# A four-layer trunk in split FP32: the scan's first two quarters prepared earlier, and the MLP's first layer with both input halves in one matmul

## The chip, the cores and the metric

The kernel runs on one core of a Trainium2 chip. The metric is the device time of one execution in microseconds, here the median of three runs. TensorE (PE) does the matrix products, VectorE (DVE) and ScalarE (ACT) the elementwise work, GpSimd (POOL) a few small sums and DMA issues, SyncE (SP) issues the loads of the weights.

## The reference

A trunk of four pre-norm residual layers on 256 tokens of width 1024. The token mixers are latent attention (MLA), block-sparse attention (MoBA), a Mamba-2 scan (SSD) and MLA again; each is followed by a dense MLP of 4096 hidden channels with a squared ReLU.

```python
def sq_relu_mlp(h, w1, w2):
    a = jax.nn.relu(h @ w1)
    return (a * a) @ w2
...
    xbc = jax.nn.silu(causal_depthwise_conv(xbc, conv_w, conv_b))
    xs, bm, cm = jnp.split(xbc, [SSD_INNER, SSD_INNER + SSD_GROUPS * SSD_STATE], axis=-1)
...
    x_dt = chunks(xh * dt[..., None])
    seg = a_cs[:, :, :, None] - a_cs[:, :, None, :]
    decay_in = jnp.exp(jnp.where(tril[None, None, :, :, None, None], seg, NEG_INF))
    cb = jnp.einsum('bclgn,bcsgn->bclsg', cc, bc)
    y_diag = jnp.einsum('bclsg,bclsgr,bcsgrp->bclgrp', cb, decay_in, x_dt)
...
    x = x + m.astype(x.dtype)
    x = x + sq_relu_mlp(rmsnorm(x, norm_mlp[i]), mlp_w1[i], mlp_w2[i]).astype(x.dtype)
```

## The kernel before

Every FP32 operand of a product is split into a high and a low part (FP32R), and a product is three matmuls: high by high, high by low, low by high (`mm3`, L521 to L523). The normalised activations stand in `hhi` and `hlo`, 256 tokens wide for each of 8 blocks of 128 channels. The weights come in units of 128 by 2048 numbers (1 MB), four slots deep: SP loads `raw`, ACT makes `whi` (L494), DVE makes `wlo` (L504), PE uses both. PE, DVE and ACT each run an order written out by hand; they meet at semaphores only. PSUM has four accumulators for the residual (`acc`) and four banks that are handed out round robin to "jobs" by `Jobs.add`. A job's first matmul waits until the bank's last job was read out.

An MLP has 16 chunks of 256 hidden channels. For a chunk PE computes the first layer ("up", `pe_channels`: two blocks of 128 hidden channels, each 8 times three matmuls of 256 columns, 48 in all) into one bank, with the 256 tokens as columns. ACT applies the ReLU (L829), DVE squares (L842), ACT makes the high part (L833), DVE the low part (L845). Then PE adds the chunk's second layer ("down", `pe_out_part`, 24 matmuls of 512 columns, L726, L727 and L730). PE's order is down of chunk c - 2, up of chunk c, so a chunk's elementwise chain has the next chunks' matmuls to run behind. The first two chunks go through `pe_first_channels` instead.

The SSD layer (line `for n in range(10)` in `pe_ssd`, `act_ssd`, `dve_ssd`) first runs ten projections `cv`, with a convolution on ACT and DVE behind each (DVE: six instructions at L1618, then ACT's SiLU at L1496); the last eight fill `xsT`, 256 channels each. Then come four quarters q of eight heads, and a fifth round that finishes the last. For a quarter PE transposes its inputs (job `xT`, L1442), DVE scales them (`xdt`, L1690, which stands under the name `xn`, and L1699), DVE forms differences of cumulated decays in `dec` (`diffs`, 16 instructions at L1631), ACT applies the exponential (`decays`, L1530), DVE multiplies by `cbm` (`decay_cb`, L1639). In a quarter PE also projects the gates `z` (two units of 48 matmuls), and computes the outputs `yd` (L1420) and `yo` (L1463), which ACT (L1570) and DVE (L1731, L1737) collect in `y_sb` (which stands under `junk`). At the next quarter's start PE turns `y_sb` (job `yT`, L1451). `dec` has four buffers, loaded by POOL; a quarter takes two.

Three rules of the hand-written order matter below. Quarter 1's first projection `("z", 2)` is written into the bank that `("xT", 1, 0)` held, so it waits for L1690 of quarter 1. DVE makes the low part of the next weight units in its own queue order, ahead of that L1690. And ACT's splits stand in its queue between the other steps.

Of the kernel before, what the change touches and what calls it, by code (L numbers as in the profile page):

```python
# [14 lines left out]
F32 = mybir.dt.float32  # L15
# [6 lines left out]
P = 128  # L22
SEQ = 256
# [79 lines left out]
def build(nc, A, out, stages):  # L103

    ctx = ExitStack()
    with ctx:
# [16 lines left out]
        hhi = sb("hhi", [P, KD, SEQ], F32R)  # L123
        hlo = sb("hlo", [P, KD, SEQ], F32R)
# [9 lines left out]
        bank = [ctx.enter_context(nc.psum_tensor(f"bank{b}", [P, 512], F32)) for b in range(4)]  # L134
# [22 lines left out]
        ulo_done = sem("ulo_done")  # L157
        out_stored = sem("out_stored")
# [130 lines left out]

        def plan_mlp(L):  # L290
            w1, w2 = A["mlp_w1"][L], A["mlp_w2"][L]
            for c in range(NCH + 1):
                if c < NCH:
                    unit(("up", L, c), KD, CH, cols(w1, c * CH, (c + 1) * CH))
                    jobs.add(("up", L, c), ready=used(("up", L, c)))
                if c >= 1:
                    unit(("down", L, c - 1), 2, DM, rows(w2, (c - 1) * CH, c * CH))
# [90 lines left out]
        def plan_ssd(L):  # L388
            w = A["ssd_w_in"][0]
            dt_col = SSD_IN + SSD_XBC  # L390
            unit("dt", KD, SSD_H, cols(w, dt_col, dt_col + SSD_H))
            jobs.add("dt", ready=used("dt"))
            for n in range(10):
                c = SSD_IN + (SSD_IN + 256 * n if n < 2 else 256 * (n - 2))
                unit(("cv", n), KD, 256, cols(w, c, c + 256))
                jobs.add(("cv", n), ready=used(("cv", n)))
                if n == 0:
                    jobs.add("scol")
                if n == 4:
                    jobs.add("tokv")  # L400
                    jobs.add("cb")
                    jobs.add("Btok")
            for q in range(5):
                if q < 4:
# [392 lines left out]

        def pe_mlp(te, j, L):
# [25 lines left out]
        def act_mlp(act, j, L):  # L824
            for c in range(NCH):
                mlp_splits(act_splits, act, L, c)
                n = mlp_base[L] + c
                ps = job_ready(act, ("up", L, c))
                nc.scalar.activation(relu[:, c % 2, :], ps[:], ACT.Relu).then_inc(freed(("up", L, c)), 1)  # L829
# [7 lines left out]
        def dve_mlp(dve, j, L):  # L837
            for c in range(NCH):
                mlp_splits(dve_splits, dve, L, c)
                n = mlp_base[L] + c  # L840
                job_copied(dve, ("up", L, c))
                nc.vector.tensor_tensor(rsq[:, c % 2, :], relu[:, c % 2, :], relu[:, c % 2, :],  # L842
                                        ALU.mult).then_inc(usq_done, 1)
# [533 lines left out]
        def pe_ssd(te, j, L):  # L1377
# [11 lines left out]

            for n in range(10):  # L1390
                if n:
                    proj(("cv", n))
                if n == 4:
# [40 lines left out]
            for q in range(5):  # L1434


                if q < 4:
                    te.wait_ge(silu_done, 2 + 2 * q + 2)
                    for c in range(T):
                        ps = open_job(te, ("xT", q, c))  # L1440
                        for i in range(4):
                            mm = nc.tensor.transpose(ps[:, i * P:(i + 1) * P], xsT[:, 4 * q + i, tok(c)], ident[:])  # L1442
                        mm.then_inc(ready(("xT", q, c)), 1)
# [35 lines left out]
        def act_ssd(act, j, L):  # L1479
# [13 lines left out]

            def silu(n):
# [31 lines left out]
            def decays(q):  # L1526
                for c in range(T):
                    b = (2 * q + c) % 4
                    act.wait_ge(dec_diff, 2 * q + c + 1)
                    nc.scalar.activation(dec[:, b], dec[:, b], ACT.Exp).then_inc(dec_exp, 1)  # L1530
# [16 lines left out]
            decays(0)  # L1547
            for q in range(5):
# [23 lines left out]
                if q < 3:  # L1572
                    decays(q + 1)
# [3 lines left out]
        def dve_ssd(dve, j, L):  # L1577
# [63 lines left out]

            for n in range(10):
# [10 lines left out]
            job_copied(dve, "cb")  # L1653
# [29 lines left out]
            for q in range(5):  # L1683
                if q < 4:
                    hs = slice(8 * q, 8 * q + 8)
                    if q:
                        dve.wait_ge(dx_done, q)
                    for c in range(T):
                        ps = job_ready(dve, ("xT", q, c))
                        nc.vector.tensor_tensor(xdt[:, c, :].rearrange("p (h d) -> p h d", h=8),  # L1690
                                                ps[:].rearrange("p (h d) -> p h d", h=8),
                                                tokv[:, c, hs].unsqueeze(2).to_broadcast([P, 8, SSD_HD]),
                                                ALU.mult).then_inc(freed(("xT", q, c)), 1)
# [3 lines left out]
                if q < 4:  # L1697
                    job_copied(dve, ("xT", q, 0))
                    nc.vector.tensor_tensor(dxdt.rearrange("p (h d) -> p h d", h=8),  # L1699
                                            xdt[:, 0, :].rearrange("p (h d) -> p h d", h=8),  # L1700
                                            tokv[:, 4, hs].unsqueeze(2).to_broadcast([P, 8, SSD_HD]),
                                            ALU.mult).then_inc(dx_done, 1)
# [22 lines left out]
                if q < 4:  # L1725
                    dve_splits(dve, ("z", 2 * q), AHEAD - 1)
                    dve_splits(dve, ("z", 2 * q + 1), AHEAD - 1)
                    if q < 3:
                        diffs(q + 1)
# [8 lines left out]
                    if q < 3:  # L1738
# [227 lines left out]
```

## Time and profile before

| | us |
|---|---|
| three runs | 1367.45, 1367.55, 1368.42 |
| their median | 1367.55 |
| the profiled execution's own time | 1368.97 |
| its span, first to last instruction | 1367.1 |
| PE busy | 1322.6 (97% of the span) |
| DVE busy | 854.2 (62%) |
| ACT busy | 664.6 (49%) |
| granted TensorE clock, mean | 0.981 |

The four MLPs run from about 168 to 349, 461 to 642, 846 to 1026 and 1179 to 1363 us of the span, the SSD layer from 643 to 842. Matmuls are pipelined: a row's length includes the filling of the array, and the rate at which PE goes on is the distance between the starts of two rows. A bracket at a row's end says how long the engine sat idle before it and what ended that.

### The profile page before, as it was taken

How to read it: one execution, taken by the hardware profiler on the slowest of the kernel's cores; microseconds unless marked ns; L12 is line 12 of the kernel's file. 1: busy time of each engine (PE TensorE's matmuls, PEld its weight loads, DVE VectorE, ACT ScalarE, POOL GpSimd, SP SyncE). 2: the span in 40 equal slices, each digit the busy share in tenths (PEclk: the TensorE clock that was granted, in tenths of full speed). 3: DMA queues.
4: the chain of work that ended last, by engine and by line, in shares of the span. 5: the costliest groups of instructions: out<-in, count | busy, mean ns of one | idle time of the engine just before them, and what ended most of it. 6: DMA issues, size and time to landing. Idle time of an engine off the chain costs nothing.

```text
span 1367.1 us, 20299 instructions
## 1 busy us (share of the span) xinstructions
PE 1322.6 (97%) x8600; PEld 1201.4 (88%) x8600; DVE 854.2 (62%) x1125; ACT 664.6 (49%) x834; POOL 40.3 (3%) x58
## 2 busy tenths in 40 slices
PE   5999999999999999998998999999999999999997
PEld 5888899999899899997997988999988888899996
DVE  4777665554655665555897786655556776665553
ACT  4555454444455554443766554544434555554442
POOL 2000000000000000000101110000000000000000
PEclk9899999999999999999998999999998999999999
DMA  8654285555655475553873444755535243475540
GB/s 246 158 159 137 93 270 192 190 192 157 182 173 181 132 244 185 185 158 104 254 226 105 134 158 133 246 187 188 187 117 180 83 136 121 169 245 185 185 154 31
DMA packets 147834, 231.06 MB, mean 169 GB/s; under 512 B 7651, under 2 KB 116493, under 8 KB 147744
## 3 DMA queue, kind: packets, MB, share of 16 engines
q1 hardware_dynamic: 144896, 221.66, 49.3%
q0 software_dynamic: 2848, 8.10, 2.8%
q8 instruction: 69, 1.13, 0.3%
q14 instruction: 21, 0.17, 0.0%
HBM read 227.08 MB, written 2.65 MB: 168 GB/s over the span
## 4 chain that ended last, share of the span: by engine, by line
PE 88%; DVE 6%; ACT 2%; DMA 2%; issue 1%; POOL 0%; SPq 0%; DVEq 0%; POOLq 0%; ACTq 0%
PE bank L521 16%; PE bank L523 15%; PE bank L522 15%; PE acc L726 11%; PE acc L727 11%; PE acc L730 11%; DVE wlo L504 2%; PE bank L1125 1%; PE bank L897 1%; DMA raw<-in_mla_w_in 1%; PE bank L1131 1%; DMA raw<-in_mla_w_ukv 1%; ACT whi L494 1%; PE bank L882 1%; PE bank L650 1%
## 5 line engine op out<-in xcount | busy, mean ns | idle before, releaser
L504 DVE TENSOR_TENSOR wlo<-raw,whi 128x2048 fp32r<-128x2048 f32 (+1 forms) x209 | 467.7, 2245 | 194.3 <-ACT whi L494 194.3
L494 ACT ACTIVATE whi<-raw 128x2048 fp32r<-128x2048 f32 (+1 forms) x209 | 389.1, 1871 | 92.3 <-PE acc L730 79.1
L521 PE MATMUL bank<-hhi,whi 128*128 128x256 f32 x1448 | 414.8, 286 | 5.3 <-DVE xn L1690 3.2
L522 PE MATMUL bank<-hlo,whi 128*128 128x256 f32 x1448 | 411.5, 284 | 0.0
L523 PE MATMUL bank<-hhi,wlo 128*128 128x256 f32 x1448 | 411.5, 284 | 0.0
L521 PEld LDWEIGHTS bank<-hhi,whi 128*128 128x128 f32 x1448 | 278.7, 192 | 11.0 <-issue 6.9
L522 PEld LDWEIGHTS bank<-hlo,whi 128*128 128x128 f32 x1448 | 278.7, 192 | 3.3 <-issue 1.0
L523 PEld LDWEIGHTS bank<-hhi,wlo 128*128 128x128 f32 x1448 | 278.6, 192 | 0.2
L727 PE MATMUL acc<-wlo,uhi 128*128 128x512 f32 x512 | 200.0, 391 | 0.0
L726 PE MATMUL acc<-whi,uhi 128*128 128x512 f32 x512 | 199.6, 390 | 0.0
L730 PE MATMUL acc<-whi,ulo 128*128 128x512 f32 x512 | 159.1, 389 | 0.0
L829 ACT ACTIVATE relu<-bank 128x512 f32<-128x512 f32 x64 | 38.2, 597 | 205.7 <-PE bank L523 205.7
L842 DVE TENSOR_TENSOR rsq<-relu 128x512 f32<-128x512 f32 x64 | 44.2, 691 | 112.1 <-ACT relu L829 112.1
L730 PEld LDWEIGHTS acc<-whi,ulo 128*128 128x128 f32 x512 | 96.1, 188 | 20.4
L727 PEld LDWEIGHTS acc<-wlo,uhi 128*128 128x128 f32 x512 | 96.3, 188 | 18.1
L726 PEld LDWEIGHTS acc<-whi,uhi 128*128 128x128 f32 x512 | 96.4, 188 | 18.1
L845 DVE TENSOR_TENSOR ulo<-rsq,uhi 128x512 fp32r<-128x512 f32 x64 | 44.3, 693 | 50.5 <-ACT uhi L833 50.5
L833 ACT ACTIVATE uhi<-rsq 128x512 fp32r<-128x512 f32 x64 | 40.5, 632 | 72.0 <-DVE rsq L842 63.2
L726 PE MATMUL acc<-whi,ohi 128*128 128x512 f32 x160 | 65.2, 408 | 0.8 <-DVE wlo L504 0.8
L727 PE MATMUL acc<-wlo,ohi 128*128 128x512 f32 x160 | 62.6, 391 | 0.0
L521 PE MATMUL bank<-whi,hhi 128*128 128x256 f32 (+1 forms) x160 | 48.4, 303 | 10.5 <-DVE wlo L504 6.7
L549 ACT ACTIVATE hhi<-bank 128x512 fp32r<-128x512 f32 x32 | 18.4, 597 | 73.5 <-PE bank L650 73.4
(214 smaller groups left out, 1633.2 us busy)
## 6 DMA issues: line engine op xcount, KB each, us to landing
raw<-in_mlp_w SPq DMA_DIRECT2D x128, 1024.0 KB, 5.3
raw<-in_ssd_w_in SPq DMA_DIRECT2D x18, 1024.0 KB, 6.0
raw<-in_mla_w_o SPq DMA_DIRECT2D x16, 1024.0 KB, 5.1
raw<-in_mla_w_ukv SPq DMA_DIRECT2D x8, 1024.0 KB, 6.4
raw<-in_moba_w_qkv SPq DMA_DIRECT2D x16, 512.0 KB, 7.4
raw<-in_ssd_w_out SPq DMA_DIRECT2D x8, 1024.0 KB, 5.0
raw<-in_mla_w_uq SPq DMA_DIRECT2D x8, 768.0 KB, 8.8
raw<-in_mla_w_in SPq DMA_DIRECT2D x4, 1024.0 KB, 7.8
```

The lines of the kernel that those rows point to most:

```text
L494: nc.scalar.activation(whi[:, s, :e], raw[:, s, :e], ACT.Copy).then_inc(w_hi_done[s], 1)
L504: nc.vector.tensor_tensor(wlo[:, s, :e], raw[:, s, :e], whi[:, s, :e].bitcast(F32), ALU.subtract).then_inc(w_split[s], 1)
L521: nc.tensor.matmul(ps, lhs[0], rhs[0], start=start, stop=False)
L522: nc.tensor.matmul(ps, lhs[0], rhs[1], start=False, stop=False)
L523: return nc.tensor.matmul(ps, lhs[1], rhs[0], start=False, stop=stop)
L726: nc.tensor.matmul(acc[t][half][:], lh, wh[:, k, n], start=begin and k == 0, stop=False)
L727: nc.tensor.matmul(acc[t][half][:], lh, wl[:, k, n], start=False, stop=False)
L730: mm = nc.tensor.matmul(acc[t][half][:], ll, wh[:, k, n], start=False, stop=end and k == 1)
L829: nc.scalar.activation(relu[:, c % 2, :], ps[:], ACT.Relu).then_inc(freed(("up", L, c)), 1)
L833: nc.scalar.activation(uhi[:, c % 2].rearrange("p a b -> p (a b)"), rsq[:, c % 2, :], ACT.Copy).then_inc(uhi_done, 1)
L842: nc.vector.tensor_tensor(rsq[:, c % 2, :], relu[:, c % 2, :], relu[:, c % 2, :], ALU.mult).then_inc(usq_done, 1)
L845: nc.vector.tensor_tensor(ulo[:, c % 2].rearrange("p a b -> p (a b)"), rsq[:, c % 2, :], uhi[:, c % 2].rearrange("p a b -> p (a b)").bitca ...
```

## The change

There are two parts.

**The MLP's first layer.** `hhi` and `hlo` become two halves of one tile `hsplit`, so that for a channel block the high and the low part lie behind each other, 512 columns. For chunks 2 to 15 of each MLP, `pe_up` streams both by the weights' high part in one matmul of 512 columns (L821 of the new kernel) and adds the weights' low part by the high input in a second one of 256 columns (L823). A block of 128 hidden channels now takes a whole bank, a chunk two of them, with the sum in two halves. ACT copies the right halves to SBUF (in place of the ReLU), DVE adds the left halves, and a second DVE pass does ReLU and square in one. The first two chunks stay as they were.

**The scan.** Quarter 0's transposes move from behind the last projection to behind `("cv", 7)`. On DVE the differences of quarter 0 move behind convolution 5, the scaled inputs behind convolution 7, the product with `cbm` behind convolution 8; on ACT the exponentials of quarter 0 move behind SiLU 6. Quarter 1's differences, exponentials and products, which stood in quarter 0 behind the split of `("z", 3)` and around the collection of `y_sb`, move to quarter 0's start, ahead of `("z", 1)`'s SiLU and ahead of L1731.

```diff
+        hsplit = sb("hsplit", [P, KD, 2, SEQ], F32R)
+        hhi, hlo = hsplit[:, :, 0, :], hsplit[:, :, 1, :]
...
+        def pe_up(te, L, c):
+            key = ("up", L, c)
+            w = hi_lo(key)
+            for m in range(2):
+                n = slice(m * P, (m + 1) * P)
+                ps = open_job(te, key + (m,))
+                for k in range(KD):
+                    nc.tensor.matmul(ps, w[0][:, k, n], hsplit[:, k].rearrange("p a n -> p (a n)"),
+                                     start=k == 0, stop=False)
+                    mm = nc.tensor.matmul(ps[:, 0:SEQ], w[1][:, k, n], hhi[:, k, :], start=False, stop=k == KD - 1)
+            mm.then_inc(used(key)[0], 1)
...
-                pe_channels(te, open_job(te, ("up", L, c)), ("up", L, c), CH)
+                pe_up(te, L, c)
...
+                    nc.scalar.activation(relu[:, c % 2].rearrange("p (m n) -> p m n", m=2),
+                                         banks[:, b:b + 2, SEQ:2 * SEQ], ACT.Copy).then_inc(up_low_out, 1)
...
+                    nc.vector.tensor_tensor(r, banks[:, b:b + 2, 0:SEQ], r, ALU.add).then_inc(up_added, 1)
+                    job_copied(dve, ("up", L, c, 0))
+                    nc.vector.scalar_tensor_tensor(out=rsq[:, c % 2, :], in0=relu[:, c % 2, :], scalar=0.0,
+                                                   in1=relu[:, c % 2, :], op0=ALU.max, op1=ALU.mult).then_inc(usq_done, 1)
...
+                if n == 7:
+                    turn_inputs(0)
...
+                if n == 7:
+                    decays(0)
...
+                        if n == 1:
+                            decays(1)
...
+                if n == 5:
+                    diffs(0)
+                if n == 7:
+                    scaled_inputs(0)
+                    state_inputs(0)
+                if n == 8:
+                    job_copied(dve, "cb")
+                    decay_cb(0, 0)
+                    decay_cb(0, 1)
...
                 if q == 0:
-                    diffs(0)
-                    decay_cb(0, 0)
-                    decay_cb(0, 1)
+                    diffs(1)
...
-                    if q < 3:
+                    if q == 0:
+                        decay_cb(1, 0)
+                        decay_cb(1, 1)
+                    elif q < 3:
                         diffs(q + 1)
```

**PE in an MLP**, from the end of a chunk's second layer into the next chunk's first layer. Before:

```order
L726 MATMUL acc<-whi,uhi 128x512
L727 MATMUL acc<-wlo,uhi 128x512
L730 MATMUL acc<-whi,ulo 128x512 x2
L521 MATMUL bank<-hhi,whi 128x256
L522 MATMUL bank<-hlo,whi 128x256
L523 MATMUL bank<-hhi,wlo 128x256
```

and in the changed kernel:

```order
L741 MATMUL acc<-wlo,uhi 128x512
L740 MATMUL acc<-whi,uhi 128x512
L741 MATMUL acc<-wlo,uhi 128x512
L744 MATMUL acc<-whi,ulo 128x512 x2
L821 MATMUL bank<-hsplit,whi 128x512
L823 MATMUL bank<-hsplit,wlo 128x256
```

Two matmuls of 256 columns became one of 512. Over the program PE has 896 matmuls fewer (four MLPs, 14 chunks, 16 each).

**DVE from the last convolution to quarter 1's scaled inputs.** L504 is a weight split, L1618 a convolution, L1690 and L1699 the scaled inputs, L1631 the differences, L1639 the product with `cbm`, L1731 and L1737 the collection of `y_sb`. Before:

```order
L1618 SCALAR_TENSOR_TENSOR cacc<-cvin,scol,cacc 128x256 x6
L1690 TENSOR_TENSOR xn<-bank,tokv 128x512 x2
L1699 TENSOR_TENSOR xn<-xn,tokv 128x512
L1631 TENSOR_SCALAR dec<-dec,tokv 128x128 x16
L1639 TENSOR_TENSOR dec<-dec,cbm 128x1024 x2
L504 TENSOR_TENSOR wlo<-raw,whi 128x2048
L1631 TENSOR_SCALAR dec<-dec,tokv 128x128 x16
L1731 TENSOR_TENSOR junk<-bank,tokv 128x512
L1737 TENSOR_TENSOR junk<-bank,junk 128x512
L1639 TENSOR_TENSOR dec<-dec,cbm 128x1024 x2
L504 TENSOR_TENSOR wlo<-raw,whi 128x2048
L1690 TENSOR_TENSOR xn<-bank,tokv 128x512 x2
```

In the changed kernel the same steps have the lines L518, L1669, L1699, L1706, L1682, L1690, L1799 and L1805. From convolution 5 to convolution 7 and what follows it:

```order
L1669 SCALAR_TENSOR_TENSOR cacc<-cvin,scol,cacc 128x256 x6
L1682 TENSOR_SCALAR dec<-dec,tokv 128x128 x16
L518 TENSOR_TENSOR wlo<-raw,whi 128x2048
L1669 SCALAR_TENSOR_TENSOR cacc<-cvin,scol,cacc 128x256 x6
L518 TENSOR_TENSOR wlo<-raw,whi 128x2048
L1669 SCALAR_TENSOR_TENSOR cacc<-cvin,scol,cacc 128x256 x6
L1699 TENSOR_TENSOR xn<-bank,tokv 128x512 x2
L1706 TENSOR_TENSOR xn<-xn,tokv 128x512
```

and on from there, through convolutions 8 and 9 to quarter 1's scaled inputs:

```order
L518 TENSOR_TENSOR wlo<-raw,whi 128x2048
L1669 SCALAR_TENSOR_TENSOR cacc<-cvin,scol,cacc 128x256 x6
L1690 TENSOR_TENSOR dec<-dec,cbm 128x1024 x2
L518 TENSOR_TENSOR wlo<-raw,whi 128x2048
L1669 SCALAR_TENSOR_TENSOR cacc<-cvin,scol,cacc 128x256 x6
L1682 TENSOR_SCALAR dec<-dec,tokv 128x128 x16
L518 TENSOR_TENSOR wlo<-raw,whi 128x2048
L1690 TENSOR_TENSOR dec<-dec,cbm 128x1024 x2
L1799 TENSOR_TENSOR junk<-bank,tokv 128x512
L1805 TENSOR_TENSOR junk<-bank,junk 128x512
L518 TENSOR_TENSOR wlo<-raw,whi 128x2048
L1699 TENSOR_TENSOR xn<-bank,tokv 128x512 x2
```

Between the last convolution and quarter 1's scaled inputs there were two sets of differences and products; now there is one. The other set, and quarter 0's scaled inputs, stand among the convolutions.

**ACT from the last two SiLUs of the convolution to the end of quarter 0.** `xsT` is the SiLU of the convolution, `dec` the exponentials, `sz` the gates' SiLU, `xn` the copy of the state, `junk` the copy of `yd`, `whi` a weight split. Before:

```order
L1496 ACTIVATE xsT<-cacc 128x512 x2
L1530 ACT_TABLE_LOAD
L1530 ACTIVATE dec<-dec 128x1024 x2
L1564 ACT_TABLE_LOAD
L1564 ACTIVATE sz<-bank 128x512
L1568 ACTIVATE xn<-bank 128x512
L494 ACTIVATE whi<-raw 128x2048
L1564 ACTIVATE sz<-bank 128x512
L1570 ACTIVATE junk<-bank 128x512
L494 ACTIVATE whi<-raw 128x2048
L1530 ACT_TABLE_LOAD
L1530 ACTIVATE dec<-dec 128x1024 x2
```

and in the changed kernel:

```order
L1550 ACTIVATE xsT<-cacc 128x512 x2
L1615 ACTIVATE sz<-bank 128x512
L1619 ACTIVATE xn<-bank 128x512
L508 ACTIVATE whi<-raw 128x2048
L1546 ACT_TABLE_LOAD
L1546 ACTIVATE dec<-dec 128x1024 x2
L1615 ACT_TABLE_LOAD
L1615 ACTIVATE sz<-bank 128x512
L1621 ACTIVATE junk<-bank 128x512
L508 ACTIVATE whi<-raw 128x2048
```

Quarter 0's exponentials left this place; quarter 1's stand now ahead of the second gate's SiLU, with a table load on either side.

## Rows read from the trace of the kernel before

**Rows 1.** The page, busy time of each engine over the span.

```profile
PE 1322.6 (97%) x8600; PEld 1201.4 (88%) x8600; DVE 854.2 (62%) x1125; ACT 664.6 (49%) x834; POOL 40.3 (3%) x58
```

**Rows 2.** Timeline of PE in the first MLP: start us, us, engine, line, operation.

```profile
299.01 0.28 PE L521 MATMUL bank<-hhi,whi 128*128 128x256 f32 x1
...
304.77 0.40 PE L726 MATMUL acc<-whi,uhi 128*128 128x512 f32 x1
...
306.15 0.39 PE L726 MATMUL acc<-whi,uhi 128*128 128x512 f32 x1
...
310.24 0.28 PE L521 MATMUL bank<-hhi,whi 128*128 128x256 f32 x1
```

**Rows 3.** Timeline of DVE, then ACT, at the first MLP's last chunk.

```profile
336.54 0.69 DVE L842 TENSOR_TENSOR rsq<-relu 128x512 f32<-128x512 f32 x1 [3.01 <-ACT relu L829]
339.38 0.69 DVE L845 TENSOR_TENSOR ulo<-rsq,uhi 128x512 fp32r<-128x512 f32 x1 [2.15 <-ACT uhi L833]
...
335.91 0.60 ACT L829 ACTIVATE relu<-bank 128x512 f32<-128x512 f32 x1 [4.71 <-PE bank L523]
338.71 0.63 ACT L833 ACTIVATE uhi<-rsq 128x512 fp32r<-128x512 f32 x1 [2.21 <-PE acc L730]
```

**Rows 4.** Timeline of PE from quarter 0's outputs to quarter 1's second projection.

```profile
730.41 1.90 PE L1420 MATMUL bank<-xn,dec 128*128 128x64 f32 x16
732.14 1.04 PE L1442 MATMUL bank<-ident,xsT 128*128 128x128 f32 x8
736.29 1.94 PE L1451 MATMUL bank<-ident,junk 128*128 128x128 f32 x8 [3.10 <-DVE junk L1737]
741.41 0.55 PE L521 MATMUL bank<-hhi,whi 128*128 128x256 f32 x1 [3.17 <-DVE xn L1690]
...
749.25 1.02 PE L1458 MATMUL bank<-xn,Btok 128*128 128x512 f32 x2
```

**Rows 5.** Timeline of DVE from convolution 5 to quarter 1.

```profile
696.11 2.29 DVE L504 TENSOR_TENSOR wlo<-raw,whi 128x2048 fp32r<-128x2048 f32 x1
...
715.75 2.71 DVE L1618 SCALAR_TENSOR_TENSOR cacc<-cvin,scol,cacc 128x256 f32<-128x256 f32 x6 [0.85 <-ACT cacc L1508]
718.38 1.28 DVE L1690 TENSOR_TENSOR xn<-bank,tokv 128x512 f32<-128x512 f32 x2
...
720.18 3.22 DVE L1631 TENSOR_SCALAR dec<-dec,tokv 128x128 f32<-128x128 f32 x16
...
731.65 3.22 DVE L1631 TENSOR_SCALAR dec<-dec,tokv 128x128 f32<-128x128 f32 x16
734.79 0.68 DVE L1731 TENSOR_TENSOR junk<-bank,tokv 128x512 f32<-128x512 f32 x1
...
736.11 2.35 DVE L1639 TENSOR_TENSOR dec<-dec,cbm 128x1024 f32<-128x1024 f32 x2
738.38 2.29 DVE L504 TENSOR_TENSOR wlo<-raw,whi 128x2048 fp32r<-128x2048 f32 x1
740.58 1.28 DVE L1690 TENSOR_TENSOR xn<-bank,tokv 128x512 f32<-128x512 f32 x2
```

**Rows 6.** Timeline of ACT in the same stretch.

```profile
718.50 0.63 ACT L1496 ACTIVATE xsT<-cacc 128x512 f32<-128x512 f32 x1 [2.26 <-DVE cacc L1618]
...
726.53 0.60 ACT L1564 ACTIVATE sz<-bank 128x512 f32<-128x512 f32 x1
...
727.50 1.91 ACT L494 ACTIVATE whi<-raw 128x2048 fp32r<-128x2048 f32 x1
...
732.20 1.28 ACT L1530 ACT_TABLE_LOAD   x1
733.50 1.06 ACT L1530 ACTIVATE dec<-dec 128x1024 f32<-128x1024 f32 x1
```

**Rows 7.** Windows: stretch, length, busy time of PE, PEld, DVE, ACT, POOL, granted clock, DMA.

```profile
353.40:357.00 3.60, 3.60 (x19) 3.60 (x19) 1.42 (x2) 0.00 (x0) 2.36 (x3) 0.53 0.37 64
...
735.80:746.00 10.20, 6.53 (x29) 6.19 (x30) 10.13 (x14) 2.31 (x6) 0.61 (x2) 0.50 0.35 119
```

More of the change, by code:

```diff
@@ L133, in build @@
         acc = [[ctx.enter_context(nc.psum_tensor(f"acc{t}{h}", [P, 512], F32)) for h in range(2)] for t in range(T)]
-        bank = [ctx.enter_context(nc.psum_tensor(f"bank{b}", [P, 512], F32)) for b in range(4)]
+        banks = ctx.enter_context(nc.psum_tensor("bank", [P, 4, 512], F32))
+        bank = [banks[:, b, :] for b in range(4)]
         raw_loaded = [sem(f"raw_loaded{s}") for s in range(SLOTS)]
@@ L157, in build @@
         ulo_done = sem("ulo_done")
+        up_low_out = sem("up_low_out")
+        up_added = sem("up_added")
         out_stored = sem("out_stored")
@@ L288, in plan_norm @@
                     jobs.add(("tr", j, t, half))
+        up_count = [0]
         def plan_mlp(L):
@@ L294, in plan_mlp @@
                     unit(("up", L, c), KD, CH, cols(w1, c * CH, (c + 1) * CH))
-                    jobs.add(("up", L, c), ready=used(("up", L, c)))
+                    if c < 2:
+                        jobs.add(("up", L, c), ready=used(("up", L, c)))
+                    else:
+                        b = 0 if jobs.last in (2, 3) else 2
+                        up_count[0] += 1
+                        for m in range(2):
+                            jobs.add(("up", L, c, m), bank=b + m, ready=used(("up", L, c)), freed=(up_added, up_count[0]))
                 if c >= 1:
@@ L402, in plan_ssd @@
                     jobs.add("Btok")
+                if n == 7:
+                    jobs.add(("xT", 0, 0))
+                    jobs.add(("xT", 0, 1))
             for q in range(5):
-                if q < 4:
+                if 0 < q < 4:
                     jobs.add(("xT", q, 0))
@@ L795, in build @@
             rounds = acc_rounds[j] + 2
+        def pe_up(te, L, c):
+            key = ("up", L, c)
+            w = hi_lo(key)
+            for m in range(2):
+                n = slice(m * P, (m + 1) * P)
[5 more added lines that the diff above has]
+            mm.then_inc(used(key)[0], 1)
         def pe_mlp(te, j, L):
@@ L1388, in pe_ssd, with turn_inputs @@
                                 ident[0:ZT, 0:ZT]).then_inc(ready("scol"), 1)
+            def turn_inputs(q):
+                te.wait_ge(silu_done, 2 + 2 * q + 2)
+                for c in range(T):
+                    ps = open_job(te, ("xT", q, c))
+                    for i in range(4):
+                        mm = nc.tensor.transpose(ps[:, i * P:(i + 1) * P], xsT[:, 4 * q + i, tok(c)], ident[:])
+                    mm.then_inc(ready(("xT", q, c)), 1)
             for n in range(10):
@@ L1434, in pe_ssd @@
             for q in range(5):
[L1437 to L1443, printed above, removed]
+                if 0 < q < 4:
+                    turn_inputs(q)
                 if q:
@@ L1492, in act_ssd, with decays @@
             dst = [BT, CT] + [xsT[:, 2 * n:2 * n + 2, :] for n in range(ZT // 2)]
+            def decays(q):
+                for c in range(T):
+                    b = (2 * q + c) % 4
+                    act.wait_ge(dec_diff, 2 * q + c + 1)
+                    nc.scalar.activation(dec[:, b], dec[:, b], ACT.Exp).then_inc(dec_exp, 1)
             def silu(n):
@@ L1522, in act_ssd @@
                                          ACT.Copy).then_inc(freed("Btok"), 1)
+                if n == 7:
+                    decays(0)
             silu(9)
             act.wait_ge(silu_done, 10)
[L1526 to L1530, printed above, removed]
             def gate_square(n):
@@ L1640, in decay_cb, with scaled_inputs, state_inputs @@
                                         ALU.mult).then_inc(dec_ready, 1)
+            def scaled_inputs(q):
+                hs = slice(8 * q, 8 * q + 8)
+                if q:
+                    dve.wait_ge(dx_done, q)
+                for c in range(T):
+                    ps = job_ready(dve, ("xT", q, c))
+                    nc.vector.tensor_tensor(xdt[:, c, :].rearrange("p (h d) -> p h d", h=8),
+                                            ps[:].rearrange("p (h d) -> p h d", h=8),
+                                            tokv[:, c, hs].unsqueeze(2).to_broadcast([P, 8, SSD_HD]),
+                                            ALU.mult).then_inc(freed(("xT", q, c)), 1)
+            def state_inputs(q):
+                job_copied(dve, ("xT", q, 0))
+                nc.vector.tensor_tensor(dxdt.rearrange("p (h d) -> p h d", h=8),
+                                        xdt[:, 0, :].rearrange("p (h d) -> p h d", h=8),
+                                        tokv[:, 4, 8 * q:8 * q + 8].unsqueeze(2).to_broadcast([P, 8, SSD_HD]),
+                                        ALU.mult).then_inc(dx_done, 1)
             for n in range(10):
@@ L1683, in dve_ssd @@
             for q in range(5):
[L1684 to L1693, printed above, removed]
+                hs = slice(8 * q, 8 * q + 8)
+                if 0 < q < 4:
+                    scaled_inputs(q)
                 if q:
```

36 lines of the change are left out of this document (19 added, 17 removed).

## The prediction

> **What bounds the kernel now.** I read the engines' busy times on the page first. PE is busy for 97% of the span [rows 1] and no other engine comes near it, so time can be won in two ways only: fewer or cheaper matmuls, or the few stretches in which PE stands still. The change does one of each, so I read two places of the timeline. The first is a chunk of the first MLP [rows 2]: the 48 matmuls of the first layer start at 299.01, the 24 of the second layer at 304.77, the next chunk at 310.24, without a gap. What the reader is to see is the distance between starts and not the length of a row. It is 5.76 us / 48 = 120.0 ns for a matmul of 256 columns and 5.47 us / 24 = 227.9 ns for one of 512. Twice the columns cost 1.9 times the time: each matmul carries about 12 ns that do not grow with its columns (2 x 120.0 - 227.9 = 12.1). The second place is the passage from the scan's quarter 0 to quarter 1 [rows 4]: PE idles 3.10 us until DVE has collected `y_sb` and, after eight transposes, 3.17 us more until DVE has scaled quarter 1's inputs. Behind that the granted clock is 0.50 for some 10 us [rows 7], that is the lower of the two levels, 1.2 GHz.
>
> **The MLP's first layer.** In 14 chunks of each of four MLPs, 16 pairs of 256-column matmuls become 16 matmuls of 512: 56 x 16 = 896 matmuls fewer. By the starts in [rows 2] each is worth 12.1 ns, 896 x 12.1 ns = 10.8 us. The columns streamed stay the same, so nothing else is removed. PE is without a gap there, so all of it lies on the path that sets the end. The trace has no steady alternation of 512 and 256 columns; what it has is the change from one kind to the other at the two borders in [rows 2], where each matmul keeps its own rate (the averages above include those borders). Bounds: the first six matmuls of the second layer go from 304.77 to 306.15, 230 ns each, which leaves 10 ns a pair and 9.0 us; the other 18 go to 310.24, 227.2 ns each, which gives 12.8 ns and 11.5 us. I take 10.8, since the average covers a whole chunk.
>
> A rule of the Trainium skill speaks against a saving of this size. It says (TensorE: Matmul & The Clock Gate, Back-to-back issue gap) that matmuls in sequence are spaced by their columns at 2.4 GHz plus 2.5 ns, a fixed part of 2.5 ns only. By it the term would be 896 x 2.5 ns = 2.2 us, an estimate from that page. This case's trace does not agree: its fixed part is 12.1 ns.
>
> What is added is elementwise work. ACT's ReLU becomes a copy of the same number of elements (0.60 us [rows 3]). DVE gets an add out of PSUM in front of the square, nearest to a pass of 0.69 us [rows 3]; with the fused ReLU and square I count 0.75 us a chunk. DVE is busy 62% [rows 1], and 56 x 0.75 = 42 us more are 3% of the span, so its throughput holds. The chain behind a chunk gets longer by that 0.75 us. Within an MLP the next first layer's or second layer's matmuls hide it, some 11 us. The tightest place is the last chunk [rows 3]: there the square ended at 336.54 + 0.69 = 337.23, and ACT's high part began at 338.71 because it waited for PE to leave the buffer, not for the square. That leaves 1.48 us, twice what is added, so I price it at nothing. If that cover were gone, each MLP's end would move by at most 0.75 us, 3 us in all. Two banks a chunk in place of one cost nothing: a pair of banks comes back two chunks later.
>
> **The scan.** What leaves the stretch between the last convolution and quarter 1 are quarter 0's scaled inputs (718.38 to 720.18, 1.80 us), 16 differences (731.65 to 734.79, 3.14 us) and two products (736.11 to 738.38, 2.27 us) [rows 5], 7.2 us of DVE. They go among convolutions 5 to 9, where DVE has little spare time: it waits some 0.85 us for ACT ahead of a late convolution. I follow the queues in the new order on the old time axis, with starts to starts from [rows 5] (split 738.38 to 740.58, 2.20; convolution 715.75 to 718.38, 2.63).
>
> DVE: convolution 5 is followed at 696.11 by differences 0 (to 699.25), then split and convolution 6 (704.08), split and convolution 7 (708.91), scaled inputs (710.71), split and convolution 8 (715.54), product (717.81), split and convolution 9 (722.64). Before, convolution 9 ended at 718.38: it is 4.3 us later. PE does not feel this, since splits stay several units ahead of it: the unit for `("z", 1)` is split at about 712.9 and used at about 721. Quarter 0's transposes (1.04 us [rows 4]) move ahead of `("cv", 8)`, so the projections end where they did.
>
> ACT (durations of [rows 6]): SiLU 9 waits for convolution 9 and is done at 723.3, the first gate and the state copy at 724.5, the split of `("z", 3)` at 726.4, then table load and two exponentials (727.7, 728.7, 729.8), table load and second gate (731.6), the copy of `yd` (about 732.2), the split of the next unit (about 734.1).
>
> DVE again: differences 1 (725.8), split at 726.4 to 728.6, products with the exponentials (731.0), collection of `y_sb` (1.32 us from 734.79 to 736.11 [rows 5]; the second half needs PE's last output, about 731.9): about 732.7. Then the split, which waits for ACT, to about 736.4, and the first scaled input of quarter 1 0.83 us later (740.58 to PE's start at 741.41 [rows 4, 5]): 737.2.
>
> PE: last output at about 731.9, transposes of quarter 1 to 732.8, no wait worth the name for `y_sb`, and the projection at 737.2 instead of 741.41. So the first of the two waits goes, and what is late next is the second: ACT's chain (SiLU 9, table loads, split) feeds the same DVE split that stands ahead of the scaled inputs. This one stays at about 3.5 us. The term is 741.4 - 737.2 = 4.2 us. The bounds are 0 (the same chain as late as before) and 8.4: both waits (6.3 us) and the price of the low clock, for which [rows 4] give 749.25 - 741.41 = 7.84 us for 48 matmuls against 5.76 at full clock [rows 2], 2.1 us.
>
> I keep the low clock where it was: an idle stretch of 3.5 us with only transposes ahead of it remains. At other places the earlier arrival of everything behind an MLP could lengthen or spare a short stretch of it. The smallest one, at 353.4, has 0.53 over 3.6 us [rows 7], so such a stretch is worth up to 1.7 us either way; I take nothing.
>
> **The sum.** 10.8 + 4.2 = 15.0 us. The profiled execution took 1368.97 us (its span 1367.1 and 1.9 around it), so this sum puts it at 1354.0. The median of the runs shown is 1367.55, 1.4 us under the profiled one, and the prediction is made for it: 1352.5 us.
>
> **The rivals.**
>
> 1. The scan gives nothing. The work moved into the convolutions delays convolution 9, ACT sits behind it, and the split ahead of quarter 1's scaled inputs comes as late as before. For it speaks that my own schedule has DVE 4.3 us late at convolution 9 and ACT waiting for it; against it, that the same schedule still ends 4.2 us early. Time: 1367.55 - 10.8 = 1356.7.
>
> 2. The low clock goes too. PE's stretch with idle time and transposes alone shrinks from 9.1 us (732.3 to 741.4) to about 5.3; the clock may not fall. Another 2.1 us: 1350.4.
>
> 3. The fixed part of a matmul is small, and the difference between 120.0 and 227.9 / 2 has another reason that belongs to the second layer's loop, where four matmuls in a row use the same stationary block. Then the long first-layer matmul would take close to 240 ns, and only the scan and some 2 us would be won: 1367.55 - 4.2 - 2 = 1361.4. The page named above would put it here. Against it: in [rows 2] the rate holds over the whole chunk, also where the stationary block changes.
>
> 4. Slower: the short matmul behind a long one takes the long one's time, because its weights cannot be loaded under it. Then a pair costs 2 x 227.9 = 455.8 ns, where before three short ones cost 360.0: 95.8 ns x 896 = 85.8 us more, less 4.2: 1449. It decides from a pair of 360 + 4.2 us / 896 = 365 ns on. Against it: short matmuls follow each other at 120 ns with a new load each, and one that follows a long one (310.24) starts on time.
>
> **How the numbers follow.** Forecast 0.71, rival 1 0.10, rival 2 0.10, rival 3 0.06, rival 4 0.03. The range takes in the forecast with its bounds (9.0 to 11.5 for the MLP, some 2 us either way for the scan, 1.7 for the clock elsewhere, which seldom all fall on one side) and rivals 1 and 2: 1348 to 1358. Rivals 3 and 4 and the far ends stay outside, under 0.2. A change under 0.2% (2.7 us) is about what a measurement of this kernel cannot tell from none. Only rival 4 is slower, 0.03; a mixture of rivals 1 and 3 could land within 0.2%, 0.01; faster 0.96.
>
> **What would show it.** In the new profile a first-layer chunk of chunks 2 to 15 should take 16 x (227.9 + 120.0) ns = 5.57 us from its first matmul to the second layer's first, against 5.76; 5.73 would be rival 3, 7.3 rival 4. DVE's busy time should rise by about 42 us with no new PE wait inside an MLP. In the scan the wait for `y_sb` should be gone or under 1 us, and the wait for quarter 1's scaled inputs should be 3 to 4 us; if it is over 6, rival 1 holds. The clock behind it tells rival 2. The prediction is wrong if PE waits anywhere among the convolutions, or if DVE's longer chain shows up as a PE wait at an MLP's end.

## The result: 7 to 12 us faster, and not the 15 forecast

The changed kernel took 1360.33 us in the median of five runs (1356.29 to 1361.44), beside 1367.45 for the kernel before (1365.89 to 1368.42): a ratio of 0.9939, 95% interval 0.9924 to 0.9953. That is 7.1 us, where 15.0 were forecast, and the time lies above the range of 1348 to 1358. A second round on another occasion (below, the changed kernel again) gave 1357.20 against 1369.21, ratio 0.9914 (0.9900 to 0.9928), 12.0 us. The sign was right, the size was not.

The engines' line on the page of the changed kernel, to be read beside [rows 1]:

```profile
PE 1315.0 (97%) x7704; PEld 1151.9 (85%) x7704; DVE 892.4 (66%) x1181; ACT 664.0 (49%) x834; POOL 40.3 (3%) x58
```

896 matmuls are gone, DVE works 38.2 us more, and its longer chain delays nobody: PE's list of waits names no step of that chain. The second layers' only wait on DVE, 0.8 us in two, is for a weight split and is as long in the kernel before.

The timeline of PE in a chunk of the first MLP, which answers to [rows 2]:

```profile
299.24 0.39 PE L821 MATMUL bank<-hsplit,whi 128*128 128x512 f32 x1
299.47 0.28 PE L823 MATMUL bank<-hsplit,wlo 128*128 128x256 f32 x1
299.58 0.40 PE L821 MATMUL bank<-hsplit,whi 128*128 128x512 f32 x1
299.81 0.28 PE L823 MATMUL bank<-hsplit,wlo 128*128 128x256 f32 x1
299.93 0.40 PE L821 MATMUL bank<-hsplit,whi 128*128 128x512 f32 x1
300.17 0.28 PE L823 MATMUL bank<-hsplit,wlo 128*128 128x256 f32 x1
300.29 0.40 PE L821 MATMUL bank<-hsplit,whi 128*128 128x512 f32 x1
...
304.77 0.28 PE L823 MATMUL bank<-hsplit,wlo 128*128 128x256 f32 x1
304.88 0.40 PE L740 MATMUL acc<-whi,uhi 128*128 128x512 f32 x1
```

The chunk's first layer goes from 299.24 to 304.88, 5.64 us, where it took 5.76 and 5.57 were forecast. A pair takes 5.64 / 16 = 353 ns and not 347.9: the long matmuls are followed after 230 to 240 ns, the short ones after 110 to 120. 56 chunks give 56 x 0.12, some 6.7 us; over the four MLPs the trace shows 6.3 us, 1.58 each.

The timeline of PE from quarter 0's last outputs to quarter 1's first projection, which answers to [rows 4]:

```profile
728.32 1.89 PE L1473 MATMUL bank<-xn,dec 128*128 128x64 f32 x16
730.21 1.06 PE L1438 MATMUL bank<-ident,xsT 128*128 128x128 f32 x8
731.12 1.06 PE L1499 MATMUL bank<-ident,junk 128*128 128x128 f32 x8
735.43 0.46 PE L535 MATMUL bank<-hsplit,whi 128*128 128x256 f32 x1 [3.25 <-DVE xn L1699]
...
742.73 1.02 PE L1506 MATMUL bank<-xn,Btok 128*128 128x512 f32 x2
```

The wait for `y_sb` (3.10 us in [rows 4]) is gone, the wait for quarter 1's scaled inputs (3.17) is still there with 3.25. What holds it is read in the timelines of DVE and then ACT, which answer to [rows 5, 6]:

```profile
718.55 2.71 DVE L1669 SCALAR_TENSOR_TENSOR cacc<-cvin,scol,cacc 128x256 f32<-128x256 f32 x6
721.17 3.22 DVE L1682 TENSOR_SCALAR dec<-dec,tokv 128x128 f32<-128x128 f32 x16
...
730.32 0.69 DVE L1805 TENSOR_TENSOR junk<-bank,junk 128x512 f32<-128x512 f32 x1
732.39 2.29 DVE L518 TENSOR_TENSOR wlo<-raw,whi 128x2048 fp32r<-128x2048 f32 x1 [1.37 <-ACT whi L508]
734.60 1.28 DVE L1699 TENSOR_TENSOR xn<-bank,tokv 128x512 f32<-128x512 f32 x2
...
721.29 0.63 ACT L1550 ACTIVATE xsT<-cacc 128x512 f32<-128x512 f32 x1 [5.75 <-DVE cacc L1669]
...
730.44 1.92 ACT L508 ACTIVATE whi<-raw 128x2048 fp32r<-128x2048 f32 x1
```

ACT sits 5.75 us until the last convolution is done, comes late to its weight split at 730.44, DVE's split waits for that, and the scaled inputs stand behind the split.

The balance of the two profiled executions (spans 1367.1 and 1358.7, 8.4 us apart), from the trace's starts at the stages' borders: the MLPs 6.3 us less, the scan layer 4.7 less, and two things that the forecast had set to nothing cost 2.6. The first is the start: PE's first projection began at 19.10 us in the changed kernel and at 16.87 before, because the first weights landed later (ACT, which waited for their load, could split them at 14.61 us, and at 12.38 before); some 0.9 us of that were made up again before the first MLP. PE's timeline of the changed kernel, then of the kernel before:

```profile
19.10 0.55 PE L535 MATMUL bank<-whi,hsplit 128*128 128x256 f32 x1 [8.57 <-DVE wlo L518]
...
16.87 0.55 PE L521 MATMUL bank<-whi,hhi 128*128 128x256 f32 x1 [6.73 <-DVE wlo L504]
```

The second is the granted clock where the last latent attention begins: in the windows view 0.51 over 3.5 us in the changed kernel, 1.00 at the same step of the kernel before, which made that layer 1.3 us longer. The changed kernel's row stands first:

```profile
1022.20:1025.70 3.50, 2.97 (x14) 3.00 (x15) 2.00 (x4) 0.42 (x2) 0.56 (x1) 0.51 0.00 0
...
1030.30:1033.80 3.50, 2.99 (x25) 3.02 (x26) 1.97 (x4) 0.39 (x2) 0.55 (x1) 1.00 0.00 0
```

### The profile page after: what moved, and what is told of

The parts are those of the page before. It is cut to its first block, busy times and chain, and to the rows that moved or that the text cites. A ratio compares the mean times of both kernels' runs of the same rounds, so it can differ in the third digit from the quotient of the medians.

```text
span 1358.7 us, 18563 instructions
## 1 busy us (share of the span) xinstructions
PE 1315.0 (97%) x7704; PEld 1151.9 (85%) x7704; DVE 892.4 (66%) x1181; ACT 664.0 (49%) x834; POOL 40.3 (3%) x58
## 4 chain that ended last, share of the span: by engine, by line
PE 84%; DVE 10%; ACT 2%; DMA 2%; issue 1%; POOL 0%; SPq 0%; DVEq 0%; POOLq 0%; ACTq 0%
PE bank L821 15%; PE acc L740 12%; PE acc L741 12%; PE acc L744 11%; PE bank L823 8%; PE bank L535 6%; PE bank L536 6%; PE bank L537 6%; DVE wlo L518 4%; DVE cacc L1669 2%; PE bank L1168 1%; PE bank L940 1%; ACT whi L508 1%; DMA raw<-in_mla_w_in 1%; PE bank L1174 1%
## 5 line engine op out<-in xcount | busy, mean ns | idle before, releaser
L518 DVE TENSOR_TENSOR wlo<-raw,whi 128x2048 fp32r<-128x2048 f32 (+1 forms) x209 | 467.4, 2245 | 162.5 <-ACT whi L508 162.4
L821 PE MATMUL bank<-hsplit,whi 128*128 128x512 f32 x896 | 318.6, 398 | 0.0
L823 PE MATMUL bank<-hsplit,wlo 128*128 128x256 f32 x896 | 251.5, 281 | 0.0
L821 PEld LDWEIGHTS bank<-hsplit,whi 128*128 128x128 f32 x896 | 168.3, 188 | 41.2
L823 PEld LDWEIGHTS bank<-hsplit,wlo 128*128 128x128 f32 x896 | 169.2, 189 | 2.2
L535 PE MATMUL bank<-hsplit,whi 128*128 128x256 f32 (+1 forms) x552 | 160.8, 291 | 5.9 <-DVE xn L1699 3.2
L536 PE MATMUL bank<-hsplit,whi 128*128 128x256 f32 (+1 forms) x552 | 157.3, 285 | 0.0
L537 PE MATMUL bank<-hsplit,wlo 128*128 128x256 f32 (+1 forms) x552 | 157.3, 285 | 0.0
L862 ACT ACTIVATE relu<-bank 128x512 f32<-128x512 f32 x56 | 33.4, 597 | 195.0 <-PE bank L823 195.0
L535 PEld LDWEIGHTS bank<-hsplit,whi 128*128 128x128 f32 (+1 forms) x552 | 106.0, 192 | 9.7 <-issue 7.7
L536 PEld LDWEIGHTS bank<-hsplit,whi 128*128 128x128 f32 (+1 forms) x552 | 106.2, 192 | 1.1 <-issue 1.0
L537 PEld LDWEIGHTS bank<-hsplit,wlo 128*128 128x128 f32 (+1 forms) x552 | 106.1, 192 | 0.2
L883 DVE TENSOR_TENSOR relu<-bank,relu 128x512 f32<-128x512 f32 x56 | 38.7, 691 | 101.7 <-ACT relu L862 101.7
```

The costliest lines, as they stand in the source:

```text
L518: nc.vector.tensor_tensor(wlo[:, s, :e], raw[:, s, :e], whi[:, s, :e].bitcast(F32), ALU.subtract).then_inc(w_split[s], 1)
L535: nc.tensor.matmul(ps, lhs[0], rhs[0], start=start, stop=False)
L536: nc.tensor.matmul(ps, lhs[0], rhs[1], start=False, stop=False)
L537: return nc.tensor.matmul(ps, lhs[1], rhs[0], start=False, stop=stop)
L821: nc.tensor.matmul(ps, w[0][:, k, n], hsplit[:, k].rearrange("p a n -> p (a n)"), start=k == 0, stop=False)
L823: mm = nc.tensor.matmul(ps[:, 0:SEQ], w[1][:, k, n], hhi[:, k, :], start=False, stop=k == KD - 1)
```

## The experiments

Theory A: the pair's price is what fell short, because a change between long and short matmuls costs extra; the scan's term was right; the rest is scatter of the start and of the low clock (for one stretch of it that stays open, as the last experiment shows). Its rivals are named with the runs.

**The MLP part alone.** The kernel before with `hsplit`, `pe_up`, the banks in pairs and the two elementwise steps that go with them; the scan stays.

```diff
-                pe_channels(te, open_job(te, ("up", L, c)), ("up", L, c), CH)
+                pe_up(te, L, c)
...
             for q in range(5):
                 if q < 4:
                     te.wait_ge(silu_done, 2 + 2 * q + 2)
```

> The MLP part alone, the scan as before. The trace of the changed kernel shows the four MLPs 1.6 us shorter each. Theory A (the short sum is the MLP's pair, which costs about 353 ns in place of 348): 6.4 us under the kernel before, 1361.0. Rival B (the pair is right on the whole and the profiled execution only looked short, because its start was 2.2 us later and one low-clock stretch was added): 10.8 us under, 1356.7. Rival C (the MLP part gives nothing in the plain runs): 1367.4.

Measured: 1362.91 us against 1369.21, ratio 0.9956 (0.9943 to 0.9969), 6.3 us less (4.2 to 7.8). That is theory A's 6.4 to within the scatter. The 10.8 of rival B lie outside the interval: the plain runs show the same short saving as the profiled ones, and this kernel's own trace has MLPs 1.58 us shorter each.

**The scan part alone.** The other half of the diff on the kernel before.

```diff
+                if n == 7:
+                    turn_inputs(0)
...
+                if n == 5:
+                    diffs(0)
...
                 pe_channels(te, open_job(te, ("up", L, c)), ("up", L, c), CH)
```

> The scan part alone, the MLP as before. Theory A: quarter 1's first projection starts some 4.5 us earlier and the low clock behind it is shorter, 4 to 5.5 us under the kernel before, 1362 to 1363.5. If the parts add up, this run and the MLP part alone give together what both gave, some 7 to 11 us. Rival (the two parts disturb each other): their sum is off by over 2 us from the whole.

Measured: 1364.45 us against 1369.21, ratio 0.9966 (0.9956 to 0.9976), 4.8 us less (3.3 to 6.0). Together the parts give 11.1, and the whole gave 12.0 in the same round (next run): they add up within the scatter.

**The changed kernel again**, unaltered.

> The changed kernel once more, unaltered, for a second profile and five more runs. Theory A: the start of the first projection at 19.1 us of the span (16.9 in the kernel before) is the scatter of the first loads, and the low-clock stretches differ from run to run: start and stretches will lie elsewhere here, the MLPs and the scan will repeat within 0.2 us. Rival E (the new layout makes the start 2.2 us later each time): 19.1 again.

Measured: 1357.20 us (1354.48 to 1359.85, six runs), 12.0 under the 1369.21 beside it. The first projection started at 19.38 us, again late, so this run alone couldn't settle the start. The MLPs repeat to 0.02 us, the scan layer to 0.2, and the last latent attention shows the same short stretch of low clock.

**Long matmuls first.** In a chunk the 16 long matmuls run in a row, then the 16 short ones.

```diff
+            ps = [open_job(te, key + (m,)) for m in range(2)]
             for m in range(2):
                 n = slice(m * P, (m + 1) * P)
-                ps = open_job(te, key + (m,))
                 for k in range(KD):
-                    nc.tensor.matmul(ps, w[0][:, k, n], hsplit[:, k].rearrange("p a n -> p (a n)"),
+                    nc.tensor.matmul(ps[m], w[0][:, k, n], hsplit[:, k].rearrange("p a n -> p (a n)"),
                                      start=k == 0, stop=False)
-                    mm = nc.tensor.matmul(ps[:, 0:SEQ], w[1][:, k, n], hhi[:, k, :], start=False, stop=k == KD - 1)
+            for m in range(2):
+                n = slice(m * P, (m + 1) * P)
+                for k in range(KD):
+                    mm = nc.tensor.matmul(ps[m][:, 0:SEQ], w[1][:, k, n], hhi[:, k, :], start=False, stop=k == KD - 1)
```

> The changed kernel with a chunk's 16 long matmuls first and its 16 short ones behind them, both banks open at once. Theory A (each change between long and short costs some 2.7 ns more than either kind in a row, and takes several matmuls to settle): the first layer of a chunk falls from 5.65 us to about 5.57, the MLPs are 4 us shorter in all than in the changed kernel, so 4 us under it: about 1356. Rival D (it is the load of another stationary block for every matmul that costs, which the grouping keeps): no change against the changed kernel, 1360, and 235 to 236 ns for the long ones in a row.

Measured: 1352.11 us (1351.52 to 1352.61), ratio to the kernel before 0.9880 (0.9867 to 0.9893), 5.1 us under the changed kernel of the same round. Its timeline of PE over one chunk:

```profile
297.80 3.79 PE L821 MATMUL bank<-hsplit,whi 128*128 128x512 f32 x16
301.42 2.08 PE L826 MATMUL bank<-hsplit,wlo 128*128 128x256 f32 x16
303.34 0.40 PE L740 MATMUL acc<-whi,uhi 128*128 128x512 f32 x1
```

16 long ones go from 297.80 to 301.42, 226 ns each, 16 short ones to 303.34, 120.0 each: 346 ns a pair, 5.54 us a chunk. Over the four MLPs that is 11.9 us less than in the kernel before, which is what the forecast had wanted from the MLP and a little more. Same work, same stationary blocks (the 128 by 128 operand that is loaded for a matmul), same banks; only the order differs, so it is the alternation that costs 7 ns a pair. Rival D falls.

**The short matmul into the other half of its bank.**

```diff
-                    mm = nc.tensor.matmul(ps[:, 0:SEQ], w[1][:, k, n], hhi[:, k, :], start=False, stop=k == KD - 1)
+                    mm = nc.tensor.matmul(ps[:, SEQ:2 * SEQ], w[1][:, k, n], hhi[:, k, :], start=False, stop=k == KD - 1)
```

> The changed kernel, but the short matmul of each pair adds into the right half of the bank (the half of the low inputs, which DVE adds to the left one anyway) and not into the left one. Theory A (the change of length costs): no difference, a pair stays at 353 ns and an MLP at the length it has in the changed kernel, 166.2 us from its first to its last second-layer matmul. Rival F (a matmul into columns that the one ahead has just written has to wait for them): the pair changes by some ns, above 355 or below 350.

Measured: in one execution 1359.06 us, an MLP 166.2 us long as in the changed kernel. Its timeline of PE:

```profile
300.12 0.40 PE L821 MATMUL bank<-hsplit,whi 128*128 128x512 f32 x1
300.35 0.28 PE L823 MATMUL bank<-hsplit,wlo 128*128 128x256 f32 x1
...
301.18 0.40 PE L821 MATMUL bank<-hsplit,whi 128*128 128x512 f32 x1
```

Three pairs in 301.18 - 300.12 = 1.06 us, 353 ns each. Which columns the short matmul writes makes no difference, and rival F falls.

**Both matmuls long.** The second one of each pair takes 512 columns, and so adds the product of the two low parts.

```diff
-                    mm = nc.tensor.matmul(ps[:, 0:SEQ], w[1][:, k, n], hhi[:, k, :], start=False, stop=k == KD - 1)
+                    mm = nc.tensor.matmul(ps, w[1][:, k, n], hsplit[:, k].rearrange("p a n -> p (a n)"), start=False, stop=k == KD - 1)
```

> The changed kernel, but the second matmul of each pair takes 512 columns too (it adds the product of both low parts, which the reference has and the kernel before leaves out). Every matmul of the chunk now has one length, and each still has another stationary block than the one ahead. Theory A: 227 ns each in a steady row, 454 a pair; 896 pairs are 90 us longer in all than in the changed kernel, about 1449. Rival D (another stationary block for every matmul is what costs): 235 to 236 ns each, 471 a pair, about 1464.

Measured: in one execution 1442.37 us, an MLP 22.2 us longer than in the changed kernel, 88.9 for four. Its timeline of PE:

```profile
299.92 0.39 PE L821 MATMUL bank<-hsplit,whi 128*128 128x512 f32 x1
300.15 0.39 PE L823 MATMUL bank<-hsplit,wlo 128*128 128x512 f32 x1
300.37 0.39 PE L821 MATMUL bank<-hsplit,whi 128*128 128x512 f32 x1
...
302.19 0.39 PE L821 MATMUL bank<-hsplit,whi 128*128 128x512 f32 x1
```

Ten matmuls in 302.19 - 299.92 = 2.27 us, 227 ns each, every one with another stationary block than the one ahead. The second layer's matmuls, where the block stays the same four times in a row, go at 227 ns too. So at this length neither the change of block nor the change between `whi` and `wlo` costs anything; with the grouped run, it is the change of length that does. The whole came out 7 us under the 1449 expected: this execution started at 16.88 us and had less low clock, 37 us in all where the changed kernel's profile has 52.

One stretch that it did without is the one behind the scan's wait. PE's timeline at quarter 1's first projection, and the window around it:

```profile
775.72 0.36 PE L535 MATMUL bank<-hsplit,whi 128*128 128x256 f32 x1 [3.25 <-DVE xn L1699]
...
775.00:789.00 14.00, 13.28 (x107) 12.83 (x107) 11.29 (x21) 6.45 (x10) 3.74 (x4) 1.00 0.52 158
```

The wait is as long as in the changed kernel, 3.25 us, and yet the clock stays at 1.00: the same wait brings the low clock in one execution and not in another.

**The split behind the scaled inputs.** On top of the grouped kernel, one DVE step moves: quarter 0's last weight split goes behind quarter 1's scaled inputs.

```diff
                 if 0 < q < 4:
                     scaled_inputs(q)
+                if q == 1:
+                    dve_splits(dve, ("z", 1))
...
-                    dve_splits(dve, ("z", 2 * q + 1))
+                    if q:
+                        dve_splits(dve, ("z", 2 * q + 1))
```

> The grouped kernel with one DVE step moved: the split of the first output unit, which in quarter 0 stands ahead of quarter 1's scaled inputs and waits for ACT, goes behind them. Theory A (this split and ACT's chain ahead of it are the rest of the wait in the scan): PE's wait of 3.2 us for quarter 1's scaled inputs goes, and the low clock behind it with it or in part: 3 to 5 us under the grouped kernel, 1347 to 1349. Rival G (something else is as late: the bank, the gates, PE's own transposes): under 1 us, 1351.5 to 1352.

Measured: 1347.15 us (1346.00 to 1348.02) against 1366.90 for the kernel before in that round, ratio 0.9851 (0.9834 to 0.9868), 19.8 us less. The ratio of the grouped kernel was 0.9880, so the move is worth about 4 us; in the two profiles the way from the second MLP's last second-layer matmul to the third MLP's first one is 208.73 us against 212.27, 3.5 less. PE's timeline, and the window behind it:

```profile
724.95 1.04 PE L1441 MATMUL bank<-ident,xsT 128*128 128x128 f32 x8
726.01 1.07 PE L1502 MATMUL bank<-ident,junk 128*128 128x128 f32 x8
...
726.83 0.36 PE L535 MATMUL bank<-hsplit,whi 128*128 128x256 f32 x1
...
726.00:740.00 14.00, 13.46 (x106) 12.79 (x107) 12.51 (x17) 6.60 (x10) 3.73 (x4) 1.00 0.46 156
```

The projection follows the transposes without a wait, and the granted clock stays at 1.00 there, which one profile can't put down to the move, since the run with both matmuls long kept 1.00 with the wait. Rival G falls: the split was all that stood between. This is the fastest version of the study.

**The kernel before again**, for a second profile.

> The kernel before once more, for a second profile of it. The first projection started at 19.1 to 19.4 us of the span in the three kernels with both parts and at 16.6 to 17.2 in those with one part or none. Scatter of the first loads: anywhere between 16.5 and 19.4 here, and in the three kernels beside this one too. Something that goes with the program: 16.9 again here, and 19.1 to 19.4 in the three others, which all have both parts.

Measured: 1365.89 us in that execution, its first projection at 16.72 us. The three beside it, all with both parts of the change, started at 18.05 (other half), 16.88 (both long) and 16.95 us (split behind the inputs):

```profile
16.95 0.55 PE L535 MATMUL bank<-whi,hsplit 128*128 128x256 f32 x1 [6.78 <-DVE wlo L518]
```

So both parts don't make a late start; it comes and goes among kernels that begin with the same instructions. That the changed kernel itself was late in both its profiles can be chance or something that goes with its program; with two profiles this stays open. Of the kernel before, the two profiled spans are 1367.1 and 1364.0 us: 3 us apart with MLPs of equal length. The second has no low clock where the block attention begins:

```profile
353.20:356.70 3.50, 3.50 (x32) 3.50 (x32) 1.54 (x4) 1.47 (x3) 1.06 (x2) 1.00 0.73 198
```

[rows 7] have 0.53 there. The low clock comes and goes from one execution to the next, 46 us in all in one profile and 53 in the other.

The stretch where the last latent attention begins doesn't look like that. The windows there in the MLP part alone, the scan part alone and this second profile of the kernel before:

```profile
1027.20:1030.60 3.40, 3.40 (x19) 3.40 (x18) 1.42 (x2) 0.00 (x0) 0.00 (x0) 0.50 0.23 81
...
1024.60:1031.40 6.80, 6.11 (x29) 6.14 (x29) 2.17 (x4) 0.58 (x2) 0.55 (x1) 0.50 0.39 95
...
1023.70:1043.00 19.30, 16.94 (x140) 16.14 (x139) 11.82 (x17) 10.40 (x18) 1.59 (x3) 1.00 0.60 219
```

All eight profiles of kernels with either part of the change have it, and neither profile of the kernel before has. So it may go with the change, though the change moves no step there; these runs don't show why.

## Why the prediction was wrong, step by step

**The MLP's pair: mis-sized.** The mechanism was right: fewer matmuls, all on PE's path, each with a fixed part. The step that failed is the price of a pair, 227.9 + 120.0 ns, which took the rates of two uniform rows for those of an alternating one. Measured it is 353 ns, a term of 6.3 us in place of 10.8. The warning stood in [rows 2]: the first six long matmuls behind the short ones took 230 ns each, the other 18 took 227.2. The prediction saw this, called it a bound and kept the mean. It was the settling behind a change of length, and in an alternating row every matmul stands right behind such a change. The bound of 9.0 us from those six was also too kind.

The rule that the prediction weighed against the rows, a fixed part of 2.5 ns, doesn't fit either: it gave 2.2 us, and in a uniform row (the grouped kernel) the fixed part is 120.0 - 106.7 = 13.3 ns over 256 columns at 2.4 GHz. The prediction also read the rule too widely: the Trainium skill (TensorE: Matmul & The Clock Gate, Back-to-back issue gap) gives the formula as the gap of an isolated matmul and says that a stream of weight loads and matmuls is spaced otherwise. This kernel is such a stream, with as many loads as matmuls [rows 1].

**The added elementwise work: right.** DVE's two passes take 0.69 us each, its busy time rose by 38.2 us where 42 were reckoned, and at an MLP's end ACT still waits for PE and not for them. The changed kernel's timelines of DVE and ACT at the first MLP's last chunk:

```profile
337.04 0.69 DVE L885 SCALAR_TENSOR_TENSOR rsq<-relu 128x512 f32<-128x512 f32 x1
...
338.49 0.63 ACT L867 ACTIVATE uhi<-rsq 128x512 fp32r<-128x512 f32 x1 [2.21 <-PE acc L744]
```

The pass ends at 337.73, ACT starts at 338.49: 0.76 us of the 1.48 are left.

**The scan: right.** Following the queues gave the projection at 737.2 on the old axis. DVE's end of convolution 5 is 696.11 there and 694.64 in the new trace, 1.47 us apart. The end of convolution 9, put at 722.64, came at 721.17, that is again 722.64 on the old axis, and the projection began at 735.43, that is 736.9. The first wait went, the second stayed at 3.25 (3.5 forecast), and the term came out at 4.7 us in the profiles and 4.8 in the runs, for 4.2. Rival 1 is refuted. Rival 2 came in part: the projection behind the wait took 742.73 - 735.43 = 7.30 us against 7.84, so the low clock was shorter but there; in the run with both matmuls long it was gone with the same wait, so its length there isn't settled by the wait alone. What stood behind the second wait was named rightly, ACT's chain and the DVE split, as the move of that split shows.

One of the signs that the prediction named as speaking against it did show, if small: PE waits among the convolutions, 0.42 us for ACT.

```profile
683.26 0.36 PE L535 MATMUL bank<-hsplit,whi 128*128 128x256 f32 x1 [0.42 <-ACT cacc L1562]
```

The first moved step, DVE's differences, starts only at 694.64 us, and the MLP part alone, whose scan is as before, has the same wait of 0.42 us. So the moved work didn't make it; what did stays open.

**The low clock and the start: underrated.** They were set to nothing, with 1.7 us either way for the clock. In the profile they cost 2.6 us (1.35 and 1.25), and the two medians of the changed kernel, taken on two occasions, differ by 3.1. Of the 7.9 us between forecast and result, 4.5 are the pair's; 0.5 the other way the scan's; the rest, some 4, is of the size of these two. The rest matters: with the measured 6.3 and 4.7 us the sum would have been 11.0 and the time 1356.5, inside the range and close to what the two parts alone (11.1) and the second occasion (12.0) gave.

Each run's mean granted clock is on record, and it goes with the time: of the changed kernel's eleven runs, the three at 0.988 to 0.989 took 1354.5 to 1356.3 us, the eight at 0.982 to 0.983 took 1356.9 to 1361.4. Where in an execution the clock fell only the profiled ones show, so the rest isn't settled further.

**Rivals 3 and 4.** Rival 3's time, 1361.4, lies close to the 1360.3 measured, but that is luck: it had some 2 us for the MLP where 6.3 were measured, and nothing for the start and the clock. Its reason is refuted, since the first layer's long matmuls do run at 227 ns in a uniform row, with another stationary block each time. Rival 4 would have needed 365 ns a pair; it is 353.

## What to carry to other kernels

Take the rate of a matmul from a row that has the mixture it will stand in; where the trace shows only uniform rows, read the first few matmuls behind a border, since they show that a change of length costs something, though not all of it: here the first six gave 350 ns a pair, and the alternation took 353. When matmuls of two lengths feed the same sums, run each length in one go if the banks allow it. And in a queue that several engines share by hand, look for the one step that waits for another engine and stands ahead of a step that PE waits for: here one moved line was worth some 4 us, nearly as much as the whole re-spread of the scan (4.8).

## What the runs showed of the hardware that was not expected

Matmuls of one length keep a steady spacing, 120.0 ns at 256 columns and 226 to 227 at 512; at 512 it is the same whether the stationary block is a new one each time or stays for four matmuls. Alternating, a pair takes 353 ns in place of 347, in a pattern that repeats every three pairs (1.06 us), and behind a border the long ones need about six matmuls to settle. Why a change of length costs some 3 ns, these runs don't show. A wait of 3.25 us at the same place of the program was followed by the low clock in the changed kernel's profiles and by full clock in the run with both matmuls long.
